# Moving three vector steps in the queues of a fused short-conv and FFN block on eight cores

## The chip, the cores and the metric

The kernel runs on all eight cores of one Trainium2 chip. Each core has a matrix engine (TensorE, PE in the rows, with PEld for its weight loads), a vector engine (VectorE, DVE), a scalar engine (ScalarE, ACT), GpSimd (POOL) and a queue that issues transfers (SyncE, SP). Each engine takes its instructions in the order in which the program lists them, and they wait for one another through semaphores. The metric is the device time of one launch in microseconds, set by the slowest of the eight cores. The cores share nothing; each works on its own 256 tokens.

## What is computed

One layer (DEPTH is 1, so the token mixer is the short gated convolution), on 2,048 tokens of width 1,024, with an FFN width of 2,816:

```
def rmsnorm(x, g):
    y = xf * lax.rsqrt(jnp.mean(xf * xf, axis=-1, keepdims=True) + RMS_EPS)
def short_conv_mixer(h, w_in, w_conv, w_out):
    b_gate, c_gate, xh = jnp.split(h @ w_in, 3, axis=-1)
    return (b_gate * causal_dwconv(c_gate * xh, w_conv)) @ w_out
def conv_ffn(h, w_up, w_conv, w_down):
    u, g = jnp.split(h @ w_up, 2, axis=-1)
    return (jax.nn.silu(causal_dwconv(u, w_conv)) * g) @ w_down

mod = silu(c) @ ada_w + ada_b              # six vectors: shift, scale, gate, twice
h = rmsnorm(x) * (1.0 + sc1) + sh1;  x = x + gt1 * short_conv_mixer(h)
h = rmsnorm(x) * (1.0 + sc2) + sh2;  x = x + gt2 * conv_ffn(h)
```

Everything is float32 to the outside.

## The kernel before

**Layout.** A core keeps its tokens along the free axis (260 columns with the halo of the two convolutions, then 258, then 256) and the features in chunks of 128 partitions: NK is 8 chunks of the model width, NF is 22 chunks of the FFN width. To get float32 accuracy from the reduced-precision matmul, every operand is split into a high and a low half, and each product is three matmuls: high weight by high value, high by low, low by high (L862, L865, L866).

**Weights.** They come in 98 units of 128x1024 (eight tiles of 128x128), in the order in which PE uses them: units 0 to 23 for the mixer's input product, 24 to 31 for its output product, 32 to 75 for the FFN's up product, the rest for the down product. SP loads a unit into one of seven buffers (`raw`). ACT copies it to the high half (`w_hi`, L418), DVE subtracts to get the low half (`w_lo`, L662), each into one of six buffers. DVE's subtraction frees the raw buffer, and so lets SP issue the load of the unit seven further on.

**The modulation vectors.** They come from 48 blocks `ada` of 128x1024, each multiplied with the conditioning vector and summed by one DVE instruction (`add_up`, L597). ACT turns the sums into `scale` (L433) and `shift` (L441 and L443).

**Steps.** From unit 8 on, the queues of ACT and DVE are written out step by step. Step s is roughly the time in which PE works on unit s. In each step DVE goes through a fixed list: the low halves of y that are due, m, x1, y, the low half of two shift columns (`make_v_shift_lo`, L706), the low half of one weight unit three ahead of PE, the `ada` block, and the low half of v. ACT has its own list: the copy of the c gate, `shift` from the `ada` block of the step before, the high half of the shift columns (L460), the squares and the high half of v for the x1 of the step, the high half of a weight unit four ahead, the tap of the convolution, and last the high half of y. Which step a piece belongs to is given by small functions (`mixer_step`, `mixer_out_step`, `ada_step`, `splits_at`, `v_shift_step`).

**y** (`make_y`, L676 to L683) is the gated convolution of chunk k, made in step 3k + 3 (k from 2 up). ACT makes its high half at that step's end (`make_y_hi`, L487). DVE makes the low half (`make_y_lo`, L687) at the start of the next step, and for the last chunk in its own step. PE starts the output product when seven low halves are there; the eighth chunk of the first three outputs is added when the last is there. In the trace y's halves are called mid_hi and mid_lo, since they share that memory, and so do those of v.

**x1** (`add_mixer`, L694) adds the gated output of the mixer to x. ACT squares it (`square`, L411) for the second norm; PE sums the squares (`sum_chunk`, L888), the first two chunks after unit 27, later ones one per unit, the last two inside and behind unit 32. **v** is x1 times the scale of the second norm; the first six outputs of the up product (units 32 to 37) are made from v and from two shift columns, before the norm is known.

**The norm.** DVE takes the mean (`take_mean`, L622, step 33), POOL raises it to the power -0.5 (L394), PE spreads the result over the partitions (`spread_rstd`, L901, half-way through unit 34), and then DVE makes h (`scale_h`, L645) and its low half (L655), two chunks per step from step 34. PE needs the eight chunks of h one after the other in unit 38.

## Time and profile before

| | |
|---|---|
| time, median of 3 runs | 328.41 us (328.29 to 330.31) |
| profiled execution, its own time | 329.78 us |
| its span, slowest core (core 6) | 328.2 us |
| span of core 7; of the six others | 326.7 us; 322.9 to 323.9 us |
| PE, PEld busy | 307.8 us (94%), 300.9 us (92%) |
| DVE, ACT, POOL busy | 246.3 us (75%), 169.6 us (52%), 4.7 us (1%) |
| HBM read | 77.69 MB, 240 GB/s over the span |

Busy shares are averages over the whole span. Matmuls are pipelined, so one lasts about 0.28 us in the rows while they start 0.12 us apart. A row of the timeline gives the start, the length, the engine, the line, what is written from what, and in square brackets the idle time of the engine before it and what ended that. A granted clock of 1.00 is 2.4 GHz for PE, and 0.50 is 1.2 GHz. The rows below are from core 7 where nothing else is said: of the two slowest cores it is the one without a long stay at the low clock, and the median run is nearer to it.

### The profile page before, as it was taken

What the parts mean: (1) busy time and instruction counts of PE and PEld (TensorE: products, weight loads), DVE (VectorE), ACT (ScalarE), POOL (GpSimd) and SP (SyncE); (2) the same over time, 40 slices, a digit from 0 to 9 for tenths busy, and PEclk for the clock granted to TensorE, in tenths of its full rate; (3) what the DMA queues carried; (4) which work ended last, traced back from release to release, by engine and by line L of the source; (5) the groups of instructions that cost most, each with busy time, mean ns of one, the idle gap of its engine ahead of it and who ended that gap; (6) DMA issues with size and microseconds to landing.
All of it is one profiled execution on the core that took longest, in us unless ns stands there. A gap on an engine that the chain in (4) does not pass through costs nothing.

```text
span 328.2 us, 7076 instructions; the slowest of 8 cores (322.9 to 328.2 us)
## 1 busy us (share of the span) xinstructions
PE 307.8 (94%) x2464; PEld 300.9 (92%) x2464; DVE 246.3 (75%) x413; ACT 169.6 (52%) x299; POOL 4.7 (1%) x10
## 2 busy tenths in 40 slices
PE   6976789999998969999999999999999999999996
PEld 3965777999997969999999999999999999999996
DVE  0788985899999999959789999977787764535510
ACT  2446544844446476747486766546464653333300
POOL 1200000000000000020000000000000000000000
PEclk9999999999999969999999999999999999999999
DMA  6999999999999999953638878786685666744000
GB/s 183 309 309 342 339 335 322 320 313 334 347 338 331 309 331 337 312 181 129 204 117 287 263 254 231 252 257 236 196 270 188 197 193 203 226 157 133 31 18 16
DMA packets 22645, 79.20 MB, mean 241 GB/s; under 512 B 2513, under 2 KB 3665, under 8 KB 22610
## 3 DMA queue, kind: packets, MB, share of 16 engines
q1 hardware_dynamic: 22610, 78.75, 74.0%
q8 instruction: 20, 0.33, 0.4%
q14 instruction: 15, 0.12, 0.2%
HBM read 77.69 MB, written 1.05 MB: 240 GB/s over the span
## 4 chain that ended last, share of the span: by engine, by line
PE 66%; DVE 14%; DMA 6%; issue 6%; ACT 4%; SPq 2%; DVEq 0%; ACTq 0%
PE ps L862 21%; PE ps L866 21%; PE ps L865 21%; DMA raw<-weights 6%; DVE ada L597 5%; DVE w_lo L662 4%; PE ps L874 2%; SPq L363 1%; PE ps L888 1%; DVE h L645 1%; DVE h_lo L655 1%; ACT w_hi L418 1%; DVE work L679 1%; DVE work L683 1%; ACT sq L450 1%
## 5 line engine op out<-in xcount | busy, mean ns | idle before, releaser
L862 PE MATMUL ps<-h_hi,w_hi 128*128 128x258 f32 (+2 forms) x472 | 133.9, 284 | 9.9 <-DVE h_lo L633 8.7
L865 PE MATMUL ps<-h_lo,w_hi 128*128 128x258 f32 (+2 forms) x472 | 133.3, 282 | 0.0
L866 PE MATMUL ps<-h_hi,w_lo 128*128 128x258 f32 (+2 forms) x472 | 133.0, 282 | 0.0
L662 DVE TENSOR_TENSOR w_lo<-raw,w_hi 128x1024 fp32r<-128x1024 f32 x95 | 114.7, 1217 | 2.9 <-ACT w_hi L418 2.7
L418 ACT ACTIVATE w_hi<-raw 128x1024 fp32r<-128x1024 f32 x95 | 99.3, 1050 | 31.4 <-PE ps L862 27.1
L862 PEld LDWEIGHTS ps<-h_hi,w_hi 128*128 128x128 f32 x472 | 89.3, 189 | 11.8 <-issue 11.8
L865 PEld LDWEIGHTS ps<-h_lo,w_hi 128*128 128x128 f32 x472 | 88.9, 188 | 0.0
L866 PEld LDWEIGHTS ps<-h_hi,w_lo 128*128 128x128 f32 x472 | 88.8, 188 | 0.0
L862 PE MATMUL ps<-mid_hi,w_hi 128*128 128x256 f32 (+2 forms) x288 | 83.1, 288 | 1.8 <-DVE mid_lo L687 1.8
L866 PE MATMUL ps<-mid_hi,w_lo 128*128 128x256 f32 (+2 forms) x288 | 82.0, 285 | 0.0
L865 PE MATMUL ps<-mid_lo,w_hi 128*128 128x256 f32 (+2 forms) x288 | 82.0, 285 | 0.0
L597 DVE SCALAR_TENSOR_TENSOR ada<-ada,cond 128x1024 f32<-128x1024 f32 x48 | 57.9, 1217 | 0.5 <-DMA ada<-ada_t 0.5
L862 PEld LDWEIGHTS ps<-mid_hi,w_hi 128*128 128x128 f32 x288 | 55.2, 192 | 2.1 <-issue 2.1
L865 PEld LDWEIGHTS ps<-mid_lo,w_hi 128*128 128x128 f32 x288 | 56.0, 195 | 0.0
L866 PEld LDWEIGHTS ps<-mid_hi,w_lo 128*128 128x128 f32 x288 | 55.2, 192 | 0.0
L753 DVE SCALAR_TENSOR_TENSOR work<-ps,gate,x 128x256 f32<-128x256 f32 x8 | 3.9, 484 | 36.3 <-PE ps L866 36.3
L512 ACT ACTIVATE work<-ps,cols_sb 128x256 f32<-128x256 f32 x19 | 8.9, 468 | 26.7 <-PE ps L866 26.7
L727 DVE SCALAR_TENSOR_TENSOR work<-ps,cols_sb,work 128x256 f32<-128x256 f32 x19 | 9.1, 481 | 11.4 <-ACT work L512 11.4
L433 ACT ACTIVATE scale<-mod_sum,scale_bias,cols_sb 128x1 f32<-128x1 f32 x16 | 6.2, 387 | 21.5 <-DVE ada L597 21.5
L516 ACT ACTIVATE work<-work 128x256 f32<-128x256 f32 x22 | 9.2, 419 | 9.0 <-DVE work L730 8.8
L852 PEld LDWEIGHTS ps<-ones 128*128 128x128 f32 x62 | 9.7, 249 | 1.5 <-issue 1.5
L730 DVE SCALAR_TENSOR_TENSOR work<-ps,cols_sb,work 128x256 f32<-128x256 f32 x19 | 9.2, 484 | 2.0
(83 smaller groups left out, 191.3 us busy)
## 6 DMA issues: line engine op xcount, KB each, us to landing
raw<-weights SPq DMA_DIRECT2D x98, 512.0 KB, 6.1
ada<-ada_t SPq DMA_DIRECT2D x48, 512.0 KB, 15.0
x<-x_t SPq DMA_DIRECT2D x2, 520.0 KB, 5.3
out_t<-work SPq DMA_DIRECT2D x8, 128.0 KB, 3.0
cols_sb<-cols SPq DMA_DIRECT2D x1, 77.5 KB, 8.5
work<-c_row SPq DMA_DIRECT2D x1, 4.0 KB
```

The costliest lines, as they stand in the source:

```text
L418: act.activation(w_hi[:, n % SPLIT, :], raw[:, n % RAW, :], ACT.Copy).then_inc(w_hi_made, 1)
L512: act.activation(z(f), u[:, HALO:N2], ACT.Copy, scale=cols[:, tap:tap + 1]).then_inc(u_tapped, 1)
L516: act.activation(z(f), z(f), ACT.Silu).then_inc(silu_made, 1)
L597: dve.scalar_tensor_tensor(out=block_of, in0=block_of, scalar=1.0, in1=cond[:], op0=ALU.mult, op1=ALU.mult, accum_out=mod_sum[:, v * NK + ...
L662: dve.tensor_tensor(w_lo[:, n % SPLIT, :], raw[:, n % RAW, :], w_hi[:, n % SPLIT, :].bitcast(F32), ALU.subtract).then_inc(w_lo_made, 1)
L727: dve.scalar_tensor_tensor(out=z(f), in0=u[:, 1:1 + OWN], scalar=tap(1), in1=z(f), op0=ALU.mult, op1=ALU.add).then_inc(u_tap1, 1)
L730: dve.scalar_tensor_tensor(out=z(f), in0=u[:, 0:OWN], scalar=tap(0), in1=z(f), op0=ALU.mult, op1=ALU.add).then_inc(convolved, 1)
L852: pe.matmul(ps[:, SUMS - 1, 0:P], ones[:], ones[:], start=True, stop=True)
L862: first = pe.matmul(out_cols, hi, v_hi, start=start, stop=False)
L865: pe.matmul(out_cols, hi, v_lo, start=False, stop=False)
L866: op = pe.matmul(out_cols, lo, v_hi, start=False, stop=stop)
L874: return pe.matmul(ps[:, o % BANKS, 0:cut.stop - cut.start], raw[:, n % RAW, tile * P:(tile + 1) * P], h_in(k)[:, cut], start=k == 0, stop ...
```

## The change

`mixer_out_step` gives one step less, so x1 moves one step to the front in DVE's queue, and with it the squares and the high half of v in ACT's queue and the low half of v at the end of DVE's step. For the y of chunks 2 to 6 the low half moves from the start of the next step into the step of y itself, behind the low half of the weights and ahead of the `ada` block. For the y of chunks 2 to 7 the high half moves ahead of ACT's work on the weights.

```
 def mixer_out_step(d):
-    return U_OUT + max(OPEN - 1, d) + 1
+    return U_OUT + max(OPEN - 1, d)
...
                         make_v_hi(d)
+                for k in range(2, NK):
+                    if mixer_step(3 * k + 2) == s:
+                        make_y_hi(k)
                 if s > TILES:
                     for n in splits_at(s):
                         split(n)
...
-                for k in range(NK):
+                for k in range(2):
                     if mixer_step(3 * k + 2) == s:
                         make_y_hi(k)
...
-                for k in range(NK - 1):
+                for k in range(2):
                     if mixer_step(3 * k + 2) == s - 1:
                         make_y_lo(k)
...
-                if mixer_step(IN_OUTS - 1) == s:
-                    make_y_lo(NK - 1)
+                for k in range(2, NK):
+                    if mixer_step(3 * k + 2) == s:
+                        make_y_lo(k)
```

No instruction is added or dropped on any engine, and the queues of PE, POOL and SP stay as they are. Lines of the changed kernel are three or four further on.

Place one: ACT's queue at steps 8 to 10. `w_hi<-raw` is the high half of a weight unit, `mid_hi<-work` that of y, `work<-ps` the copy of the c gate. Before:

```order
L418 ACTIVATE w_hi<-raw 128x1024 x2
L487 ACTIVATE mid_hi<-work 128x258 x2
L418 ACTIVATE w_hi<-raw 128x1024 x2
L487 ACTIVATE mid_hi<-work 128x258
L474 ACTIVATE work<-ps,cols_sb 128x4
```

and with the change:

```order
L418 ACTIVATE w_hi<-raw 128x1024 x2
L487 ACTIVATE mid_hi<-work 128x258 x3
L418 ACTIVATE w_hi<-raw 128x1024 x2
L474 ACTIVATE work<-ps,cols_sb 128x4
L475 ACTIVATE work<-ps 128x256
```

The high half of y of chunk 2 has moved ahead of the high halves of two weight units, 12 and 13.

Place two: DVE's queue from the three x1 on. `x<-ps,gate,x` is x1, `w_lo` the low half of a weight unit, `ada` the block of the modulation, `mid_lo<-x` the low half of v, `mid_lo<-shift` the low half of two shift columns. Before:

```order
L694 SCALAR_TENSOR_TENSOR x<-ps,gate,x 128x258 x3
L662 TENSOR_TENSOR w_lo<-raw,w_hi 128x1024
L597 SCALAR_TENSOR_TENSOR ada,mod_sum<-ada,cond 128x1024
L700 SCALAR_TENSOR_TENSOR mid_lo<-x,scale,mid_hi 128x258 x3
L694 SCALAR_TENSOR_TENSOR x<-ps,gate,x 128x258
L706 TENSOR_TENSOR mid_lo<-shift,mid_hi 128x2x2
L662 TENSOR_TENSOR w_lo<-raw,w_hi 128x1024
```

and with the change:

```order
L697 SCALAR_TENSOR_TENSOR x<-ps,gate,x 128x258 x3
L665 TENSOR_TENSOR w_lo<-raw,w_hi 128x1024
L600 SCALAR_TENSOR_TENSOR ada,mod_sum<-ada,cond 128x1024
L703 SCALAR_TENSOR_TENSOR mid_lo<-x,scale,mid_hi 128x258 x3
L697 SCALAR_TENSOR_TENSOR x<-ps,gate,x 128x258
L665 TENSOR_TENSOR w_lo<-raw,w_hi 128x1024
L600 SCALAR_TENSOR_TENSOR ada,mod_sum<-ada,cond 128x1024
L703 SCALAR_TENSOR_TENSOR mid_lo<-x,scale,mid_hi 128x258
L697 SCALAR_TENSOR_TENSOR x<-ps,gate,x 128x258
L709 TENSOR_TENSOR mid_lo<-shift,mid_hi 128x2x2
```

The weights behind the three x1 are now those of unit 29, before they were those of unit 30. Ahead of the first low half of shift columns there stood three low halves of v and one x1 behind the last `ada` block; now there stand one low half of v and one x1.

Place three: DVE's queue at the third low half of shift columns. Before:

```order
L597 SCALAR_TENSOR_TENSOR ada,mod_sum<-ada,cond 128x1024
L700 SCALAR_TENSOR_TENSOR mid_lo<-x,scale,mid_hi 128x258
L694 SCALAR_TENSOR_TENSOR x<-ps,gate,x 128x258
L706 TENSOR_TENSOR mid_lo<-shift,mid_hi 128x2x2
L662 TENSOR_TENSOR w_lo<-raw,w_hi 128x1024
```

and with the change:

```order
L600 SCALAR_TENSOR_TENSOR ada,mod_sum<-ada,cond 128x1024
L703 SCALAR_TENSOR_TENSOR mid_lo<-x,scale,mid_hi 128x258
L709 TENSOR_TENSOR mid_lo<-shift,mid_hi 128x2x2
L665 TENSOR_TENSOR w_lo<-raw,w_hi 128x1024
L600 SCALAR_TENSOR_TENSOR ada,mod_sum<-ada,cond 128x1024
```

The last x1 has left its place ahead of the shift columns.

## Rows read from the trace of the kernel before

**Rows 1.** Cores: span and mean granted clock.
```profile
core 6: 328.2 us, clock 0.990
core 7: 326.7 us, clock 0.995
```

**Rows 2.** Timeline, PE, core 7: start us, length us, what [idle before, releaser].
```profile
102.76 0.36 PE L862 MATMUL ps<-mid_hi,w_hi 128*128 128x258 f32 x1 [1.61 <-DVE mid_lo L687]
...
114.63 0.28 PE L866 MATMUL ps<-mid_hi,w_lo 128*128 128x258 f32 x1
...
117.40 1.30 PE L888 MATMUL ps<-ones,sq 128*86 128x1 f32 x12 [2.49 <-ACT sq L411]
...
133.14 0.55 PE L888 MATMUL ps<-ones,sq 128*86 128x1 f32 x6
...
141.81 0.80 PE L901 MATMUL ps<-ident,rstd_col 86*128 86x86 f32 x6
...
155.59 0.36 PE L862 MATMUL ps<-h_hi,w_hi 128*128 128x258 f32 x1 [0.33 <-DVE h_lo L655]
```

**Rows 3.** Timeline, DVE, core 7, from y of chunk 2 to y of chunk 3.
```profile
62.88 0.43 DVE L683 TENSOR_TENSOR work<-ps,work 128x258 f32<-128x258 f32 x1 [0.17 <-DVE work L679]
63.92 0.43 DVE L687 TENSOR_TENSOR mid_lo<-work,mid_hi 128x258 fp32r<-128x258 f32 x1 [0.62 <-ACT mid_hi L487]
64.27 2.35 DVE L662 TENSOR_TENSOR w_lo<-raw,w_hi 128x1024 fp32r<-128x1024 f32 x2
...
71.92 0.43 DVE L683 TENSOR_TENSOR work<-ps,work 128x258 f32<-128x258 f32 x1 [0.54 <-PE ps L866]
```

**Rows 4.** Timeline, ACT, core 7, the same steps.
```profile
60.05 1.99 ACT L418 ACTIVATE w_hi<-raw 128x1024 fp32r<-128x1024 f32 x2
63.40 0.42 ACT L487 ACTIVATE mid_hi<-work 128x258 fp32r<-128x258 f32 x1 [1.36 <-DVE work L683]
```

**Rows 5.** Timeline, DVE, core 7, around the low half of y of chunk 6.
```profile
101.05 1.22 DVE L597 SCALAR_TENSOR_TENSOR ada<-ada,cond 128x1024 f32<-128x1024 f32 x1
...
102.19 0.42 DVE L687 TENSOR_TENSOR mid_lo<-work,mid_hi 128x258 fp32r<-128x258 f32 x1
102.53 1.22 DVE L662 TENSOR_TENSOR w_lo<-raw,w_hi 128x1024 fp32r<-128x1024 f32 x1
```

**Rows 6.** Timeline, DVE, core 7, from the weights of unit 29 to h.
```profile
113.92 1.22 DVE L662 TENSOR_TENSOR w_lo<-raw,w_hi 128x1024 fp32r<-128x1024 f32 x1
...
116.20 1.27 DVE L694 SCALAR_TENSOR_TENSOR x<-ps,gate,x 128x258 f32<-128x258 f32 x3
...
119.67 1.27 DVE L700 SCALAR_TENSOR_TENSOR mid_lo<-x,scale,mid_hi 128x258 fp32r<-128x258 f32 x3
120.86 0.47 DVE L694 SCALAR_TENSOR_TENSOR x<-ps,gate,x 128x258 f32<-128x258 f32 x1
...
126.68 0.47 DVE L700 SCALAR_TENSOR_TENSOR mid_lo<-x,scale,mid_hi 128x258 fp32r<-128x258 f32 x1
...
127.83 0.17 DVE L706 TENSOR_TENSOR mid_lo<-shift,mid_hi 128x4 fp32r<-128x4 f32 x1 [0.27 <-ACT mid_hi L460]
...
138.37 0.15 DVE L622 TENSOR_SCALAR mean_sq<-ps 86x3 f32<-86x3 f32 x1
...
140.84 1.23 DVE L662 TENSOR_TENSOR w_lo<-raw,w_hi 128x1024 fp32r<-128x1024 f32 x1
142.72 0.48 DVE L645 SCALAR_TENSOR_TENSOR h<-x,scale,ps 128x258 f32<-128x258 f32 x1 [0.66 <-PE ps L901]
```

**Rows 7.** Timeline, ACT, core 7, the first square.
```profile
116.85 0.40 ACT L411 ACTIVATE sq<-x 128x258 f32<-128x258 f32 x1
```

**Rows 8.** Timeline, POOL, core 7, the power of the second norm.
```profile
138.67 1.70 POOL L394 TENSOR_TENSOR rstd_col<-mean_sq,minus_half 86x3 f32<-86x3 f32 x1 [122.96 <-DVE mean_sq L622]
```

**Rows 9.** Windows, core 7: length, busy of PE, PEld, DVE, ACT, POOL, clock, DMA, GB/s.
```profile
119.40:122.60 3.20, 3.20 (x17) 3.20 (x17) 3.20 (x9) 2.41 (x7) 0.00 (x0) 0.50 1.01 339
```

**Rows 10.** Windows, core 6, the same columns.
```profile
117.60:124.10 6.50, 6.47 (x34) 6.50 (x35) 6.50 (x13) 5.19 (x13) 0.00 (x0) 0.50 0.97 322
```

## The prediction

> **What bounds the kernel now.** I read the cores first. Cores 6 and 7 are the slow ones [rows 1], and only they set the metric. The two differ by 1.5 us. Core 6 had a stay of 6.5 us at clock 0.50 [rows 10] where core 7 had one of 3.2 us [rows 9]. The profiled execution took 329.78 us at a span of 328.2, so 1.6 us lie outside the span; core 7's 326.7 would make about 328.3 us, which is the median of 328.41. So I work on core 7 and add to the median. With core 6's longer stay the same kernel takes some 1.4 us more.
>
> Then PE's timeline, since PE is busy 94%. Between 100 and 156 us PE stands idle at three places that the change can reach [rows 2]: 1.61 us for the low half of y of chunk 6, 2.49 us for the square of the first x1, and 0.33 us for the last low half of h. From 155.59 us on no PE row shows a wait, so the end of the kernel moves by as much as that row moves. The question is what holds that row.
>
> That needs DVE's timeline. From unit 29's weights at 113.92 to the mean at 138.37 [rows 6] DVE waits for no work of PE; its only stops are two for the shift columns like the one at 127.83, with 0.27 us idle each. The chain to the end is: mean 138.37, POOL ready at 138.67 + 1.70 = 140.37 [rows 8], PE spreads at 141.81, DVE makes the first h at 142.72 after 0.66 us idle. From there to 155.59 it is one chain of DVE and ACT. PE came to its spreading 1.4 us after POOL was ready. So DVE and PE are nearly level here: PE binds by 0.66 us at the first h, and behind it stands DVE's queue.
>
> **The change part by part.**
>
> *High half of y ahead of ACT's weights, chunk 2.* ACT did the weights of units 12 and 13 at 60.05 while it waited for y; the high half of y followed at 63.40 [rows 4]. Now ACT waits for y first, and the weights start at about 63.40 + 0.33 = 63.73 (the 0.42 us row overlaps its successor by 0.09). DVE's low half of unit 12 follows an ACT row by its length and a hand-over: 1.04 us by half of the 1.99 us pair plus overlap, and 0.10 us as from 63.40 + 0.42 to 63.92 [rows 3, 4]. It starts at 64.87 instead of 64.27: 0.60 us late. DVE is full behind it, except for the 0.54 us stop at 71.92 [rows 3]. Of that, 0.17 us is the usual wait for its own result (62.88 shows it), so 0.37 us could absorb. The delay that reaches the later stage, call it L, is between 0.60 - 0.37 = 0.23 us and 0.60 us. I take 0.40 us, since the row names PE as the releaser but PE's work for that chunk should have ended some us before, so the stop may move along. A value below zero has no source here, as nothing is taken off DVE. For the later chunks ACT's weights are delayed too, to the end of the high half of y, but DVE takes that unit only after one more low half of weights, y's low half and an `ada` block, at least 1.14 + 0.34 us for the block and y's low half by the starts in [rows 5]; the high half and ACT's weights take 0.42 + 1.04, and DVE's own weights, 1.2 us, come on top of the cover. Nothing.
>
> *Low half of y in its own step.* It goes ahead of one `ada` block, 1.14 us [rows 5]. For chunk 6, which PE waits for, PE starts 1.14 us earlier and idles about 0.4 us instead of 1.61. But the last chunk's low half keeps its place in DVE's queue, so PE only waits there for what it won. Worth nothing by 111 us. No later DVE instruction moves.
>
> *x1 one step ahead.* The three x1 start at 113.92 + L instead of 116.20: 2.28 us earlier. They take 1.27 - 0.08 = 1.19 us. The square follows x1 by 0.65 us [rows 6, 7], PE by another 0.55 us [rows 2]. PE's last product row ends at 114.91, and the sum can start at 113.92 + 1.20 = 115.12: the stop of 2.49 us shrinks to 0.2, and the second square costs about as much again, hidden before in the 1.30 us of sums. The clock then has no such long rest to fall after, and 3.2 us at half speed [rows 9] are 1.6 us of work regained. PE is 2.5 + 1.6 = 4.1 us ahead and comes to its spreading at about 137.7 us.
>
> *What DVE makes of it.* DVE executes the same instructions between 113.92 and the mean. Only waits can differ. The low half of the shift columns cannot start before 1.15 us after the end of its `ada` block: 127.83 against 126.68, where the block ended and v's low half began [rows 6]. That gate goes over ACT's two shift instructions and its high half. Before, the first of these had three low halves of v (119.67 to 120.86) and an x1 (0.40) in front, 1.59 us, and no wait. Now there are one of each, 0.80 us, and a wait of 0.35 us (start against start; the rows' 0.27 us idle is the same wait, counted from the end of a row that overlaps its successor by 0.08). The second has 0.80 us before and now. The third had 0.80 us and has now only v, 0.40 us, and waits 0.75 instead of 0.35. Sum: 0.75 us more waiting. The fourth has nothing in front, before and now. So the mean moves from 138.37 to 139.12 + L, later, not earlier.
>
> *What waits for what in the new order.* x1 of chunk d now stands right behind PE's unit 24 + d. With DVE's queue as summed, x1 of chunk 7 comes at 131.8 + L, and PE, whose sum of squares behind unit 31 was at 133.14 [rows 2], has ended that unit at about 133.14 - 4.1 = 129.0 + L; DVE doesn't wait. What is queued behind x1 is the weights of three units on, 1.19 to 1.6 us later than before; unit 29's are ready at 116.5, PE takes them at 119.6. The last quarter of unit 32 needs x1 of chunk 7 and comes for it at about the same time, 132.3; a loss there ends in PE's stop below.
>
> *The chain again.* POOL is ready at 139.12 + 0.30 + 1.70 = 141.12 + L and PE spreads at 141.2 + L. DVE, after unit 37's weights (140.84 + 0.75 + L, 1.14 long), is free for h at 142.73 + L; the spreading allows it at 142.1 + L, as 142.72 followed 141.81 by 0.91. The first h was at 142.72. So it moves by L alone. PE's three gains end in a stop of 3.5 us ahead of the spreading.
>
> *The clock.* That stop, 3.5 us and then 0.6 us of tiny matmuls, is as long as the rest that now brings the clock down (2.49 us and 1.30 us of sums). The 1.61 us stop did not. I expect the fall here. PE's way from its spreading to the last k of unit 38 is 155.59 - 0.33 - 141.81 = 13.45 us, so PE would be there at 154.65 + L, 0.94 us ahead of h at 155.59 + L. A stay like core 7's loses 1.6 us, of which 0.94 are covered: 0.66 us on the path.
>
> *The loads.* Units 29 and 30 get their low halves later, by 1.19 us (three x1) and 1.6 us, and SP's loads of units 36 and 37 wait for these. Unit 37's low half is made at 140.84 [rows 6], over 20 us on: nothing. SP's `ada` loads stand behind them in its queue and are used eight blocks on; nothing. The bound of both is a delay of 1.6 us if a load were just in time, and no row shows one.
>
> Sum on core 7: 0.40 + 0.66 = +1.06 us. Onto the median: 328.41 + 1.06 = **329.5 us**, 0.3% slower; against the profiled execution's 329.78, with its long stay gone, 0.3 us less.
>
> A rule of the Trainium skill (Perfetto Trace Analysis, Identifying the Most-Contended Engine) speaks for another end: improve the engine with the highest occupancy, for TensorE by the share of its weight loads. The page of the profile gives 92% there and 75% for DVE, so by that rule PE's idle time is what to remove; that is rival B. The trace of this stretch disagrees, since DVE has no idle there but 0.54 us.
>
> **The rivals.**
>
> A, the low clock stays long (15%): as on core 6, 6.4 us, so 3.2 us of work lost, 2.3 us after the cover of 0.94. 328.41 + 0.40 + 2.3 = 331.1 us, slower. It decides itself by where PE's stop of 3.5 us lies against the clock's changes; two of eight cores had a long stay before, and only cores 6 and 7 count. It passes the 1% bound only with a second fall near 115 us.
>
> B, PE alone is the bound (5%): all 4.1 us come through, 324.3 us. It needs the mean to leave DVE's queue at about 134 us, and the queue's sum speaks against it.
>
> C, no fall of the clock at the new stop (20%): only L remains, 328.8 us.
>
> D, the shift columns are ready without a wait (10%): if the gate comes from ACT being busy and not from the `ada` block, DVE loses its two waits of 0.35 us; 328.41 + 0.40 - 0.70 = 328.1 us. A part of PE's 0.66 us could come with it, 327.5 us.
>
> The forecast itself has 45%, 329.2 to 329.8 us by the bounds of L; 5% are for what I don't see.
>
> **The numbers.** A measurement of this kernel tells about 1%, 3.3 us, from no change. All cases but B lie within: 0.90. Faster by more: 0.05 (B). Slower by more: 0.05, part of A and the unseen. The range leaves out B and the tails: 327.8 to 331.1 us.
>
> **What would show it.** In the changed profile: the first square's PE stop is under 0.5 us and the clock is 1.00 from 115 to 125; the low halves of the shift columns wait three times at about 0.3, 0.3 and 0.7 us; the mean is at 139.1 us or later on core 7; PE waits over 3 us for POOL at its spreading, and the clock falls within some us of it. If the mean comes before 138 us, my sum of DVE's queue is wrong; if the weights of unit 12 are not late, L is; if PE doesn't wait for POOL, the whole account of the bound is.

## The result, and the profile after

Timed beside each other, nine executions each, the changed kernel took 332.39 us in the median and the kernel before 329.69 us. The ratio of the times is 1.0079, with a 95% interval of 1.0047 to 1.0111: 0.8% slower, about 2.6 us. The prediction said 329.5 us, 0.3% slower, with a range up to 331.1 us. The direction is right, and the time lies outside the range.

The profiled execution took 332.39 us. On its page PE is busy for 309.2 us (93%), with 301.9 us of weight loads (91%), and DVE for 246.1 us (74%): the work is the same. On the counting: in a part of the executions of every kernel some cores have a mean granted clock of about 0.91, so the ratio leaves out the executions that this made slow, and below I compare the spans of the cores at 0.98 or more (rounded), kernel by kernel.

**The cores.** This is the view that shows the surprise. The list of cores of the changed kernel, span and mean granted clock:

```profile
core 0: 327.6 us, clock 0.994
core 1: 327.6 us, clock 0.995
core 2: 327.6 us, clock 0.995
core 3: 329.2 us, clock 0.990
core 4: 323.8 us, clock 1.000
core 5: 327.8 us, clock 0.995
core 6: 327.7 us, clock 0.995
core 7: 330.9 us, clock 0.985
```

Before, cores 0 to 5 had 322.9 to 323.9 us and only cores 6 and 7 were longer [rows 1]. Now seven cores are long, and a single one is short. Five of the six short cores became 3.7 to 5.6 us longer; core 6 is 0.5 us shorter.

**The part up to the spreading went as the prediction had it.** PE's timeline on core 7 (start, length, and in brackets the idle time before and what ended it):

```profile
103.73 0.36 PE L866 MATMUL ps<-mid_hi,w_hi 128*128 128x258 f32 x1 [0.47 <-DVE mid_lo L690]
...
112.84 0.36 PE L866 MATMUL ps<-mid_hi,w_hi 128*128 128x258 f32 x1 [1.25 <-DVE mid_lo L690]
...
117.17 1.30 PE L892 MATMUL ps<-ones,sq 128*86 128x1 f32 x12
...
143.42 1.55 PE L905 MATMUL ps<-ident,rstd_col 86*128 86x86 f32 x6 [3.01 <-POOL rstd_col L394]
```

The stop for y's low half of chunk 6 fell from 1.61 us to 0.47 us, and PE waits 1.25 us for chunk 7 instead. The stop of 2.49 us at the first square [rows 2] is gone. PE now stands still for 3.01 us ahead of its spreading.

The same stretch in DVE's timeline on core 7:

```profile
116.03 1.27 DVE L697 SCALAR_TENSOR_TENSOR x<-ps,gate,x 128x258 f32<-128x258 f32 x3
...
124.51 0.17 DVE L709 TENSOR_TENSOR mid_lo<-shift,mid_hi 128x4 fp32r<-128x4 f32 x1 [0.27 <-ACT mid_hi L460]
...
137.74 0.16 DVE L709 TENSOR_TENSOR mid_lo<-shift,mid_hi 128x4 fp32r<-128x4 f32 x1 [0.67 <-ACT mid_hi L460]
...
141.27 0.15 DVE L625 TENSOR_SCALAR mean_sq<-ps 86x3 f32<-86x3 f32 x1
...
145.09 0.48 DVE L648 SCALAR_TENSOR_TENSOR h<-x,scale,ps 128x258 f32<-128x258 f32 x1
```

The waits for the shift columns are there (0.27, 0.27 on another row, and 0.67 us), and the mean comes later. Core 7 started its work 1.5 us later than in the profile before, so I count from the first product m (the first `work<-ps,work` of DVE, at 50.63 us before and 52.13 us after). The mean was 87.74 us behind it and is now 89.14 us, so 1.40 us later; on the five other cores on which nothing had delayed it before it is 1.43 to 1.45 us.

**The clock.** These windows (length, busy time of PE, PEld, DVE, ACT and POOL with counts, clock, DMA share, GB/s) are from core 0, core 7 and core 4 of the changed kernel, in this order:

```profile
142.90:146.10 3.20, 3.20 (x17) 3.20 (x17) 2.03 (x6) 1.68 (x6) 0.00 (x0) 0.50 0.62 206
```
```profile
143.10:149.50 6.40, 6.08 (x28) 6.12 (x29) 4.58 (x10) 4.05 (x10) 0.17 (x1) 0.51 0.43 145
```
```profile
142.00:157.00 15.00, 14.41 (x116) 14.05 (x117) 13.31 (x30) 10.74 (x23) 0.00 (x0) 1.00 0.57 175
```

Behind the stop the clock falls to its lower level, 1.2 GHz, for 3.2 us on core 0 and for about 6.4 us on cores 3 and 7. On core 4 alone it doesn't fall. Core 4 is also the one short core. But a stay of 3.2 us loses 1.6 us, and core 4 is 3.8 us shorter than core 0.

**The tail.** The rest lies where nobody waits for anything. DVE adds each finished output of the down product to the result, so the distance of its starts is PE's time for one output, 66 matmuls. First two such rows of the kernel before on core 7, then on core 0:

```profile
277.39 0.49 DVE L753 SCALAR_TENSOR_TENSOR work<-ps,gate,x 128x256 f32<-128x256 f32 x1 [3.82 <-PE ps L866]
...
285.17 0.48 DVE L753 SCALAR_TENSOR_TENSOR work<-ps,gate,x 128x256 f32<-128x256 f32 x1 [3.89 <-PE ps L866]
```
```profile
275.64 0.48 DVE L753 SCALAR_TENSOR_TENSOR work<-ps,gate,x 128x256 f32<-128x256 f32 x1 [3.52 <-PE ps L866]
...
283.12 0.48 DVE L753 SCALAR_TENSOR_TENSOR work<-ps,gate,x 128x256 f32<-128x256 f32 x1 [3.59 <-PE ps L866]
```

It is 7.78 us on core 7 and 7.48 us on core 0. In the changed kernel core 0 has the longer one, and core 4 the shorter; here are core 0's rows and then core 4's:

```profile
278.30 0.48 DVE L756 SCALAR_TENSOR_TENSOR work<-ps,gate,x 128x256 f32<-128x256 f32 x1 [3.82 <-PE ps L870]
...
286.07 0.48 DVE L756 SCALAR_TENSOR_TENSOR work<-ps,gate,x 128x256 f32<-128x256 f32 x1 [3.88 <-PE ps L870]
```
```profile
276.16 0.48 DVE L756 SCALAR_TENSOR_TENSOR work<-ps,gate,x 128x256 f32<-128x256 f32 x1 [3.52 <-PE ps L870]
...
283.64 0.48 DVE L756 SCALAR_TENSOR_TENSOR work<-ps,gate,x 128x256 f32<-128x256 f32 x1 [3.59 <-PE ps L870]
```

The clock is 1.00 in both. The windows from 160 to 320 us say so, first core 0 and then core 4 of the changed kernel:

```profile
160.00:320.00 160.00, 160.00 (x1353) 160.00 (x1352) 112.99 (x177) 80.42 (x124) 0.00 (x0) 1.00 0.63 193
```
```profile
160.00:320.00 160.00, 160.00 (x1384) 160.00 (x1384) 113.08 (x178) 80.72 (x124) 0.00 (x0) 1.00 0.62 193
```

PE is busy all the time at full clock and starts 1,353 matmuls on the one core and 1,384 on the other, 31 more. So PE has **two paces**. In the down product (256 columns) the matmuls start 117.8 ns or 113.3 ns apart; in the up product ahead of it (258 and 256 columns mixed) they start 118.8 or 117 ns apart. From the last k of unit 38 to the end that is 3.6 us between cores 0 and 4 here, and 3.8 us between cores 7 and 0 of the kernel before. Ahead of unit 38 all cores of both kernels have one pace, 120.0 ns at 260 columns, and the last thing that happens before they part is PE's wait for h in that unit. The changed kernel's core 4 in PE's timeline:

```profile
155.42 0.36 PE L866 MATMUL ps<-h_hi,w_hi 128*128 128x258 f32 x1 [0.27 <-DVE h_lo L658]
...
156.33 0.36 PE L866 MATMUL ps<-h_hi,w_hi 128*128 128x258 f32 x1 [0.32 <-DVE h_lo L658]
```

Its seven other cores have no such wait: 1.6 us of work lost to the clock brings them to unit 38 after h is ready. Before, every core had the wait of 0.33 us [rows 2]; six then went fast and cores 6 and 7 didn't.

### The profile page after: what moved, and what is told of

Read it like the earlier page. It is cut to its first block, busy times and chain, and to the rows that moved or that the text cites. A ratio compares the mean times of both kernels' runs of the same rounds, so it can differ in the third digit from the quotient of the medians.

```text
span 330.9 us, 7076 instructions; the slowest of 8 cores (323.8 to 330.9 us)
## 1 busy us (share of the span) xinstructions
PE 309.2 (93%) x2464; PEld 301.9 (91%) x2464; DVE 246.1 (74%) x413; ACT 169.6 (51%) x299; POOL 4.7 (1%) x10
## 4 chain that ended last, share of the span: by engine, by line
PE 60%; DVE 14%; issue 9%; ACT 8%; DMA 7%; POOLq 1%; DVEq 0%; ACTq 0%; SPq 0%
PE ps L866 19%; PE ps L869 18%; PE ps L870 18%; DVE ada L600 5%; DMA raw<-weights 4%; DVE w_lo L665 4%; ACT w_hi L418 3%; DMA x<-x_t 3%; PE ps L878 2%; PE ps L856 1%; ACT h_hi L455 1%; PE ps L905 1%; DVE x L697 1%; ACT shift L443 1%; DVE work L682 1%
## 5 line engine op out<-in xcount | busy, mean ns | idle before, releaser
L869 PE MATMUL ps<-h_lo,w_hi 128*128 128x258 f32 (+2 forms) x472 | 133.3, 282 | 0.0
L866 PEld LDWEIGHTS ps<-mid_hi,w_hi 128*128 128x128 f32 x288 | 56.2, 195 | 2.1 <-issue 2.1
L869 PEld LDWEIGHTS ps<-mid_lo,w_hi 128*128 128x128 f32 x288 | 55.3, 192 | 0.0
L730 DVE SCALAR_TENSOR_TENSOR work<-ps,cols_sb,work 128x256 f32<-128x256 f32 x19 | 9.1, 481 | 13.1 <-ACT work L512 13.1
L856 PEld LDWEIGHTS ps<-ones 128*128 128x128 f32 x62 | 10.4, 264 | 1.5 <-issue 1.5
L487 ACT ACTIVATE mid_hi<-work 128x258 fp32r<-128x258 f32 x8 | 3.2, 417 | 16.1 <-DVE work L686 16.1
```

What stands on the lines that cost most here:

```text
L730: dve.scalar_tensor_tensor(out=z(f), in0=u[:, 1:1 + OWN], scalar=tap(1), in1=z(f), op0=ALU.mult, op1=ALU.add).then_inc(u_tap1, 1)
L856: pe.matmul(ps[:, SUMS - 1, 0:P], ones[:], ones[:], start=True, stop=True)
L866: first = pe.matmul(out_cols, hi, v_hi, start=start, stop=False)
L869: pe.matmul(out_cols, hi, v_lo, start=False, stop=False)
```

## The experiments

The theory, T1: the stop of 3 us brings the clock down; PE is late at unit 38; without a wait for h there it keeps the slower pace to the end; so nearly every core is as long as the worst two were. The rivals were that the loss comes from ACT's late weights (T2), that the pace belongs to a core or to chance (T3), and that only the clock's stay counts (T4). The mark "short" below is a span up to 326.5 us, which parts the two groups in most kernels; for the kernel before it holds for 259 of 320 cores (81%) over all the comparisons, for the changed kernel for 7 of 60 (12%).

### The two halves of the change apart

Only x1's step:

```diff
-    return U_OUT + max(OPEN - 1, d) + 1
+    return U_OUT + max(OPEN - 1, d)
```

> Only x1's step is moved; both halves of y stay where they were. Theory T1 (what costs is the chain PE ahead, stop of about 3 us at the spreading of rstd, clock at 0.50 behind it, PE late at unit 38 and without a wait there, and then the slower of PE's two paces to the end on most cores): all of it comes from x1's step, so this is as slow as the changed kernel, ratio to the kernel before 1.005 to 1.010; the stop of 1.6 us for y's low half of chunk 6 is there, the stop at the first square is gone, the stop at the spreading is 2.6 to 3.0 us; time of one output of the down product 7.77 us on six or more cores. Rival T2 (the loss comes from ACT's weights of units 12 and 13 being late): ratio 1.000 +- 0.002, and the changed kernel is slower than this by 0.4 to 3 us. Rival T3 (the pace belongs to the core or to chance, nothing of the program decides it): the cores at 7.48 us are about as many as in the kernel before, five or six of eight.

Measured: 7 of 42 cores short, the median span 328.6 us. That is the changed kernel's picture (328.0 us). The ratio in device time is 0.9948 (0.9887 to 1.0009), where T1 had 1.005 to 1.010; cores at the clock of 0.91 set the time of most executions here, in both kernels, so I go by the spans. The four profiled cores at full clock all wait 3.0 us at the spreading, have no wait in unit 38, and take the slow pace.

Only the halves of y:

```diff
+                for k in range(2, NK):
+                    if mixer_step(3 * k + 2) == s:
+                        make_y_hi(k)
...
+                for k in range(2, NK):
+                    if mixer_step(3 * k + 2) == s:
+                        make_y_lo(k)
```

> Only the two halves of y are moved; x1 keeps its old step. T1: PE's stops at the first square (2.5 us) stay, no stop of 3 us at the spreading, a wait at unit 38 of 0.3 us as before, four or more cores at 7.48 us an output in the down product: ratio to the kernel before 1.000 to 1.002 (the delay L of DVE, 0.2 to 0.6 us). T2: as slow as the changed kernel, 1.008. The x1 of chunk 0 on core 7 comes later than before by L, which this run measures.

Measured: 21 of 30 cores short, median 325.4 us, near the kernel before (81%, 324.9 us); no ratio was taken. So T2 and T3 fall: x1's step takes the short cores away, and y's doesn't. Counted from the first m, the first x1 comes 66.18 us later here and 65.57 us in the kernel before; in the kernel with x1's step alone it is 63.29 us, in the changed one 63.92 us. So the delay L is **0.61 to 0.63 us**, where I had taken 0.40. The rows that show it in the changed kernel are ACT's and DVE's on core 7. The high half of y of chunk 2 and the weights of units 12 and 13 behind it:

```profile
64.90 0.42 ACT L487 ACTIVATE mid_hi<-work 128x258 fp32r<-128x258 f32 x1 [3.26 <-DVE work L686]
65.23 1.99 ACT L418 ACTIVATE w_hi<-raw 128x1024 fp32r<-128x1024 f32 x2
```
```profile
66.37 2.36 DVE L665 TENSOR_TENSOR w_lo<-raw,w_hi 128x1024 fp32r<-128x1024 f32 x2 [0.52 <-ACT w_hi L418]
...
74.04 0.43 DVE L686 TENSOR_TENSOR work<-ps,work 128x258 f32<-128x258 f32 x1 [0.55 <-PE ps L870]
```

DVE waits 0.52 us for the weights, and its stop of 0.54 us for y of chunk 3 [rows 3] is still there with 0.55 us. It absorbed nothing, since it moved along.

### Taking the fall of the clock away

Two ways. The first does real work ahead of the spreading; the second fills the stop with matmuls that nobody needs.

```diff
-                    if i == 2 and o == 1:
+                    if i == 2 and o == 3:
                         spread_rstd(1)
```

> The changed kernel with PE's spreading of rstd two outputs of unit 34 later, 24 matmuls of 0.12 us, that is 1.45 us of work done ahead of the stop. Both theories: the stop shrinks from 3.0 us to 1.5 us, DVE's and ACT's queues keep their times, and the clock does not fall. T1: PE then comes to unit 38 some 3 us earlier and waits there for h, 2 us in all; the faster pace follows (7.48 us an output) on most cores; spans 323 to 324.5 us, as core 4 of the changed kernel, which had no fall, and the time 324 to 326 us; ratio 0.985 to 0.993, or 0.997 if one core stays at the slow pace. T3: pace as before by core or chance, two or more cores slow, spans 327: time 328 to 329, ratio 0.998 to 1.002. T4 (only the clock's stay counts): time as 328.4 + L at the most, the pace unchanged at 7.77 us.

```diff
                     if i == 2 and o == 1:
+                        for _ in range(10):
+                            pe.matmul(ps[:, RSTD, 384:512], ones[:], ones[:], start=True, stop=True)
                         spread_rstd(1)
```

> The changed kernel with ten dummy matmuls of 128 columns (ones by ones, into a part of PSUM that nothing reads) ahead of PE's spreading of rstd, about 0.25 us each by the warm-up rows, so that PE stands still for about 0.5 us instead of 3.0 us; no real work is moved. T1 (the clock's fall behind the stop makes PE late at unit 38, so no wait for h there, and without such waits the slower pace holds to the end): the clock stays at 1.00, unit 38 has two waits of about 0.3 us as on core 4 of the changed kernel, and nearly every undisturbed core takes 7.48 us an output of the down product, spans 323 to 324.5 us; ratio to the kernel before 0.99 to 1.00. Rival T5 (what made the spreading-later kernel fast was its 1.45 us of work done ahead and the longer waits, not the clock): slow pace on most cores, spans 326 to 327.5 us.

Measured: 33 of 34 cores short with the spreading later (median 324.7 us), 32 of 34 with the dummy work (324.9 us). The second is the cleaner test, since no real work moves. PE's timeline on its core 5:

```profile
140.07 2.39 PE L1017 MATMUL ps<-ones 128*128 128x128 f32 x20
143.23 0.87 PE L905 MATMUL ps<-ident,rstd_col 86*128 86x86 f32 x6 [0.77 <-POOL rstd_col L394]
...
156.64 0.36 PE L866 MATMUL ps<-h_hi,w_hi 128*128 128x258 f32 x1 [0.26 <-DVE h_lo L658]
...
157.56 0.36 PE L866 MATMUL ps<-h_hi,w_hi 128*128 128x258 f32 x1 [0.33 <-DVE h_lo L658]
```

The dummies leave 0.77 us of the stop. The clock stays at 1.00, and the two waits in unit 38 are those of core 4 of the changed kernel. All four profiled cores at full clock go fast. T4 falls: a fall of 3.2 us costs 1.6 us in PE's work, and these cores end 4.1 us earlier than an ordinary core of the changed kernel, counted from the first m. The last k of unit 38 comes only 0.54 us earlier (105.64 against 106.18 us); the rest is the pace behind it. The device time of the spreading-later kernel's one execution with all cores above 0.98 was 326.94 us; no ratio was taken.

### Is it the clock, or the wait in unit 38?

In both of these the clock stay and the missing waits went together. This one delays h by making DVE stand still behind the mean, and leaves the rest of the changed kernel as it is:

```diff
                     take_mean(1)
+                    dve.wait_ge(rstd_made, 2)
```

> The changed kernel with one more wait: DVE waits right behind its mean until POOL has made rstd, so DVE's queue and with it every h of unit 38 come about 1.1 us later, while POOL takes 0.85 us instead of 1.70 us and PE's stop at the spreading is 2.15 us instead of 3.0 us. T1 (waits in unit 38 set PE's pace to the end): PE waits there again, once to three times, 0.5 to 1.2 us in all, even on cores whose clock falls; 8 of 10 undisturbed cores take the fast pace, and their spans are 324.5 to 325.5 us, 3 us shorter than most of the changed kernel's 328 although h is later: ratio to before 0.998 to 1.004. Rival T2 (the clock and DVE's delay alone count): spans 328 to 329 us, 1 us longer than in the changed kernel, and short spans on 1 to 2 of 10.

Measured: the ratio to the kernel before is 1.004 (0.9997 to 1.0082), an interval that overlaps the changed kernel's. The median span is 326.7 us, and 35 of 38 cores are at or below 328 us (33 of 60 in the changed kernel); 17 are at or below the mark of 326.5 us. I had expected 324.5 to 325.5 us; h came 1.26 us later instead of 1.1, and the cores started up to 2 us late in that session. All four profiled cores at full clock wait three times in unit 38 and go fast. Core 5 is the one to read, as only there the clock fell. A window of it, and PE's timeline:

```profile
143.00:149.00 6.00, 5.88 (x37) 5.91 (x38) 3.60 (x8) 2.79 (x8) 0.00 (x0) 0.72 0.60 197
```
```profile
143.12 0.87 PE L906 MATMUL ps<-ident,rstd_col 86*128 86x86 f32 x6 [2.15 <-POOL rstd_col L394]
...
157.67 0.36 PE L867 MATMUL ps<-h_hi,w_hi 128*128 128x258 f32 x1 [0.25 <-DVE h_lo L658]
...
158.66 0.36 PE L867 MATMUL ps<-h_hi,w_hi 128*128 128x258 f32 x1 [0.39 <-DVE h_lo L658]
...
159.58 0.36 PE L867 MATMUL ps<-h_hi,w_hi 128*128 128x258 f32 x1 [0.33 <-DVE h_lo L658]
```

The clock is at its lower level for about half of that window, PE waits three times in unit 38 all the same, and one output of the down product then takes 7.48 us. The remaining 167.3 us from the last wait to the end are those of the changed kernel's core 4 (167.5 us). So a kernel whose h is later has shorter cores; in device time that isn't shown. On cores at full clock it is the waits, and not the clock's fall, that go with the fast pace.

### Is it what is waited for, or where?

PE waits for its own last matmul, which needs no data, once ahead of unit 39 and once ahead of the last k of unit 38, the place of the wait for h. The rows show such a wait without an idle time: the next matmul starts 0.43 us behind the one before instead of 0.12 us.

```diff
+                if o == V_OUTS + 1:
+                    pe.wait_ge(chunk_done, up_chunk(V_OUTS))
```

> The changed kernel with one more wait on PE: ahead of unit 39 it waits for its own last matmul of unit 38, 0.2 to 0.4 us idle, no data needed. T1 in its narrow form (any short wait of PE at this place sets the faster pace): six or more cores at 7.48 us an output of the down product instead of one, spans 324 to 325 us, ratio to the kernel before 0.985 to 0.995. T1 in its wide form (it must be DVE's h that is waited for, or a wait within a product) and T3: 7.77 us stays on most cores, spans 0.3 us longer than in the changed kernel, ratio 1.008 to 1.010.

```diff
+                    if o == V_OUTS and k == NK - 1:
+                        pe.wait_ge(own_done, 1)
-                    up_product(U_UP + o, o, k, k)
+                    op = up_product(U_UP + o, o, k, k)
+                    if o == V_OUTS and k == NK - 2:
+                        op.then_inc(own_done, 1)
```

> The changed kernel with PE's wait for its own matmul ahead of the last k of unit 38 instead of at the start of unit 39: the place at which the kernel before waits for the last low half of h. T8 (the place of the stop in the sequence decides, not what it waits for): the fast pace on about as many cores as in the kernel before, 0.6 to 0.9 of the undisturbed ones, spans 324.5 us; ratio to before 0.99 to 1.00. T9 (what it waits for, or how long, decides): 0.1 to 0.2 of the cores as with the wait ahead of unit 39, spans 328 us.

Measured: ahead of unit 39, 7 of 52 cores short, median 329.6 us, ratio 1.011 (1.0014 to 1.0206). Counted from the first m, a slow core ends 0.3 to 0.4 us later than in the changed kernel, so the wait only adds its length. In the profile one of six cores at full clock went fast. Ahead of the last k of unit 38, 12 of 18 cores short, median 325.9 us and none over 327.7. Both profiled cores at full clock went fast, with the clock's fall in front as before; their spans of 327.0 and 327.4 us lie over the mark. PE's rows at that wait on core 0, and two windows of the same core:

```profile
159.16 0.28 PE L871 MATMUL ps<-h_hi,w_lo 128*128 128x258 f32 x1
159.59 0.36 PE L867 MATMUL ps<-h_hi,w_hi 128*128 128x258 f32 x1
```
```profile
143.00:150.00 7.00, 6.91 (x34) 6.94 (x35) 5.39 (x13) 4.51 (x11) 0.00 (x0) 0.55 0.55 188
160.00:320.00 160.00, 160.00 (x1384) 160.00 (x1383) 113.45 (x178) 82.08 (x126) 0.00 (x0) 1.00 0.65 194
```

The same wait helps in one place and not in the other, so the place decides, not the data. The same wait ahead of unit 39 in the kernel before:

> The kernel before with PE's wait for its own last matmul of unit 38 ahead of unit 39. In the kernel before, 79% of the undisturbed cores have the short spans (fast pace), set at their one wait of 0.33 us for h in unit 38; in the changed kernel with this same extra wait 14% had. T6 (every stop sets the pace anew, and this one sets it badly): the share of short spans falls to 10 to 30%, most spans 327 to 328. T7 (a stop can only help, or only a stop inside unit 38 counts): the share stays at 0.7 to 0.9, spans 0.3 us longer than before.

Measured: 7 of 12 short, median 325.9 us. Of the four profiled cores at full clock, each with its 0.33 us wait for h in unit 38, two were fast and two slow. Twelve cores don't tell 58% from 81%, so this one is inconclusive.

Over all the profiles, cores at full clock, by what PE waits for in unit 38 (own matmuls apart): no wait, 17 of 17 slow. One wait of about 0.33 us, 11 of 15 fast in the kernel before and the one with the halves of y alone. Two or three waits, 43 of 46 fast. What it is in the engine that a wait there sets right, no run shows.

Cores listed at 0.91 don't follow this. On the profiled ones the clock is 0.81 through unit 38 and for tens of us behind it, and 1.00 later on. Here is core 0 of the kernel with x1's step alone:

```profile
156.00:166.00 10.00, 10.00 (x77) 10.00 (x77) 8.04 (x24) 5.09 (x11) 0.00 (x0) 0.81 0.54 165
```

It had no wait in unit 38 and none later, and yet an output of its down product takes 7.48 us. So did all ten such cores without a wait there: four in this kernel, two in the control below, four with the dummy work. A wait in unit 38 is therefore not the only way to the fast pace.

The changed kernel once more, beside other experiments, as a control against the session and the chip:

> The changed kernel unaltered, beside the same runs of the kernel before as the two others, on whatever chip this is. T1: 1 to 2 of 10 undisturbed cores have short spans (323.5 us), the others 327.5 to 331 us. T3 (chance or the chip decides): the share is that of the kernel before on this chip, 8 of 10.

Measured: 9 of 56 short, median 328.8 us, against 82 of 104 (79%) of the kernel before in the same session; ratio 1.0149 (1.0069 to 1.0229). As the whole cause, chance and chip are ruled out.

### A version that uses it

DVE's queue decides how early h is, so I took its waits away: the mean one low half of weights earlier, and the low halves of the shift columns behind those of the weights, on top of the later spreading. The cut shows only the order of the calls, without the loops around them:

```diff
-                    make_v_shift_lo(i)       # ahead of split and mean
-                    split(n)
-                    take_mean(1)
+                    take_mean(1)
+                    split(n)
+                    make_v_shift_lo(i)
```

> The spreading-later kernel with two swaps in DVE's queue: the mean one low half of weights (1.13 us) earlier, and the low halves of the shift columns behind the weights' low half instead of ahead (takes DVE's waits of 0.27, 0.67 and 1.07 us away). T1 with DVE's queue as the bound up to unit 38: the mean comes 2.07 us earlier, of which the spreading can use 1.7 us until PE comes to it; the first h is 2.0 us earlier, PE still waits for h in unit 38 (1.3 us in all), the fast pace stays on 9 of 10 undisturbed cores, and spans are 1.7 to 2.0 us under those of the spreading-later kernel: 322.5 to 323; ratio to before 0.98 to 0.99. Rival (PE's own work is the bound from the spreading on): spans as in the spreading-later kernel, the waits at unit 38 gone, and with them the fast pace: 327.

Measured: 26 of 30 short, median 323.5 us, 1.2 us under the spreading-later kernel instead of 1.7 to 2.0. The mean is 2.72 us earlier, more than expected, but PE still stopped for POOL. POOL's one instruction, 1.70 to 1.75 us in the profiles up to there [rows 8], took 3.98 us on four cores and 2.84 us on four others. Three waits in unit 38 didn't always help either: two of six cores stayed slow. I put an `ada` block back between the mean and the weights (again only the order of the calls).

```diff
                     take_mean(1)
-                    split(n)                 # unit 36
                 for j in blocks:
                     add_up(j)
+                for n in late:
+                    split(n)
```

> As the mean-and-shift kernel, but the low half of weights that stood right behind the mean in DVE's queue goes behind the `ada` block that follows. There POOL's 86x3 power took 2.84 or 3.98 us instead of 1.70 us, one or two DVE instructions of 1.14 us longer, and PE stood still 1.3 us for it. T10 (a TENSOR_TENSOR of DVE on 1024 columns beside POOL's start holds POOL up, an `ada` block does not): POOL takes 1.70 us again, PE comes to the spreading without a stop or with under 0.3 us, the first h is 1.5 us earlier than there; two or three waits for h in unit 38 with 0.9 us in all, fast pace on 8 of 10 undisturbed cores, spans of these 321.8 to 322.5 us, ratio to before 0.98 to 0.99 where no core falls into the slow pace. Rival T11 (POOL is held up by any DVE instruction that follows within its time): POOL 2.84 us or more, spans 323.

Measured: T10 failed. POOL took 4.0 us on six cores and 1.7 to 1.8 us on two. Median span 323.6 us. POOL's row and the DVE rows beside it on core 4:

```profile
138.84 4.00 POOL L394 TENSOR_TENSOR rstd_col<-mean_sq,minus_half 86x3 f32<-86x3 f32 x1 [122.45 <-DVE mean_sq L625]
```
```profile
138.61 1.21 DVE L600 SCALAR_TENSOR_TENSOR ada<-ada,cond 128x1024 f32<-128x1024 f32 x1
139.75 0.08 DVE L600 DVE_READ_ACCUMULATOR ada<-ada,cond 128x1 f32 x1
139.75 2.35 DVE L665 TENSOR_TENSOR w_lo<-raw,w_hi 128x1024 fp32r<-128x1024 f32 x2
142.03 0.17 DVE L709 TENSOR_TENSOR mid_lo<-shift,mid_hi 128x4 fp32r<-128x4 f32 x1
```

POOL ended at 142.84, 0.74 us behind the end of the two low halves of weights (139.75 + 2.35 = 142.10), where DVE has only a tiny instruction left. In the kernel before it ended at 140.37 [rows 8], 0.7 us behind the end of an `ada` block at 139.66, where DVE happened to stand still for the shift columns. DVE need not stand still, though. On core 2 of the ada-between kernel POOL ended at 139.15 + 1.70 = 140.85, in the middle of two low halves of weights, and again 0.7 us behind the end of an `ada` block:

```profile
139.15 1.70 POOL L394 TENSOR_TENSOR rstd_col<-mean_sq,minus_half 86x3 f32<-86x3 f32 x1 [122.46 <-DVE mean_sq L625]
```
```profile
138.92 1.22 DVE L600 SCALAR_TENSOR_TENSOR ada<-ada,cond 128x1024 f32<-128x1024 f32 x1
140.06 2.36 DVE L665 TENSOR_TENSOR w_lo<-raw,w_hi 128x1024 fp32r<-128x1024 f32 x2
```

So POOL doesn't need 1.70 us: it waits for the end of a DVE instruction, the first, the second or the third, and ends 0.6 to 0.75 us behind it. The Trainium skill (SBUF — State Buffer, SBUF: two separate sides) says that DVE and GpSimd share one pair of ports under an exclusive lock, held for a whole instruction by whichever starts first, where DVE reads two SBUF inputs and GpSimd reads SBUF too. The trace agrees in that POOL always ends behind the end of such a DVE instruction. It doesn't show DVE held up in return: the two low halves of core 2 take 2.36 us with 0.79 us of POOL's row beside them, and 2.35 us on core 4. Nor does it show why POOL is passed over for two instructions on core 4 and for none on core 2.

The same kernel with only x1's step moved (both halves of y as before), which saves L:

> As the ada-between kernel, but both halves of y in the places of the kernel before: only x1's step is moved. The delay L of DVE that the high half of y of chunk 2 brings (0.61 to 0.64 us by the starts of the first x1 against the first product of c, in the runs of the two halves of the change) goes away: mean, first h and end 0.6 us earlier than in the ada-between kernel, spans of fast undisturbed cores 321.2 to 321.9 us, if DVE's queue still sets the end; nothing, if PE's own work does. Share of fast cores 8 of 10 by T1; fewer if the waits in unit 38 go.

Measured: 40 of 42 short, median 322.9 us, 0.7 us under the ada-between kernel: the expected 0.6 us. One execution had all cores above 0.98 and took 325.55 us; five such of the kernel before lay between 326.95 and 331.11 us.

Then the POOL theory, put to the test in this last kernel by making DVE wait behind its mean until rstd is made:

```diff
                     take_mean(1)
+                    dve.wait_ge(rstd_made, 2)
```

> As the ada-between kernel with only x1's step moved, and DVE now waits right behind its mean until POOL has made rstd. T12 (POOL's power needs a stretch of 0.75 to 0.85 us in which DVE stands still: its rows ended 0.7 to 0.75 us behind a DVE instruction's end in every trace, and took 0.85 us on the one core where DVE happened to stand still at once): POOL's row takes 0.85 us on all undisturbed cores, DVE loses about 1.2 us there and waits no more for the first h, PE comes to its spreading without a stop, two or three waits for h in unit 38, fast pace on 8 to 9 of 10 undisturbed cores, and their spans lie at 321.3 to 322 us, without the 323 to 324 of cores on which POOL took 4.0 us. Rival T13 (POOL's time of 1.7 to 4.0 us is its own or set by something else): 1.7 us or more here, and the 1.2 to 2 us that DVE stands still come on top: spans 323 to 325 us.

Measured: POOL took 0.85 us on all eight cores. POOL on core 2, and DVE behind the mean there:

```profile
136.78 0.85 POOL L394 TENSOR_TENSOR rstd_col<-mean_sq,minus_half 86x3 f32<-86x3 f32 x1 [121.54 <-DVE mean_sq L622]
```
```profile
137.81 1.23 DVE L597 SCALAR_TENSOR_TENSOR ada<-ada,cond 128x1024 f32<-128x1024 f32 x1 [1.18 <-POOL rstd_col L394]
```

48 of 48 cores were short, and the median was 322.4 us. T12 held for POOL and for the pace; the spans, 321.6 to 324.2 us, reach higher than the 321.3 to 322 us expected. The repeat:

> The kernel of the POOL-gap run unaltered, for its time against the kernel before. T1 and T12: all undisturbed cores at the fast pace, spans 321.5 to 324.5 us, as in 48 of 48 there; device time of an undisturbed execution 325 to 326.5 us against 327 to 330 us of the kernel before, ratio 0.985 to 0.993.

Measured: 28 of 28 short, median 322.4 us again. But no execution of either run had all cores above 0.98, and the device time was set by cores at 0.91: ratio 1.0077 (1.0003 to 1.0151), where I had expected 0.985 to 0.993. On cores at full clock the median span is 2.5 us below that of the kernel before and 5.6 us below that of the changed one. In device time no gain is shown: the cores at 0.91 were no earlier than the kernel before's (medians of about 332.0 and 331.6 us in the repeat).

## Why the prediction was off, point by point

**The step that failed**: "Cores 6 and 7 are the slow ones [rows 1], and only they set the metric." I took two spans of one profile for a property of two cores. Over 320 core spans of the kernel before, 61 are long, and every core number has some. The two were the cores on which the fast pace of the tail had not set in. The view that would have told it was at hand: PE busy all the way from 156 us at clock 1.00 and yet core 7 is 3.5 us longer than core 0, with the rows of the down product 7.78 us against 7.48 us apart. I followed the chain only to 155.59 us, where waits end, and took "the end moves by as much as that row moves" for granted. That holds only at one pace.

On a slow core the sum was nearly right. The ordinary slow core took 326.7 us before (core 7) and takes 327.6 us now; counted from the first m that is +1.15 us where I had +1.06. Luck had a part in it: L was 0.2 us too small, and what the clock's stay left on the path was 0.54 us and not 0.66. What I missed is that almost every core is now slow. The slowest of eight is then drawn from seven or eight slow cores instead of one or two, with all their late starts and long stays at the low clock. Core 7 of the profile had both: it started 1.5 us late, and its clock stayed low for 6.4 us, 1.6 us of work more than core 0. That makes 330.9 us. Rival A had this mechanism and 331.1 us, by the argument that only two cores count; with eight it is the ordinary case. How much of the 2.6 us is the one or the other, I haven't separated.

**L**: taken as 0.40 us between bounds of 0.23 and 0.60; measured 0.61 to 0.63 us. The upper bound was the right value; the stop that I let absorb 0.20 us moves along with DVE.

**The low half of y**: right. The stop of chunk 6 is 0.47 us (forecast 0.4), and PE waits for chunk 7 instead.

**x1 earlier, the first square**: right. No stop there and clock 1.00.

**The shift columns**: right. Waits of 0.27, 0.27 and 0.67 us in the rows, where I had written 0.35, 0.35 and 0.75 start against start. The mean comes 0.80 us later with x1's step alone (forecast 0.75), and 1.44 us with L.

**The stop of 3.5 us and the fall of the clock**: the stop is 3.01 us (forecast 3.5), and the clock fell on seven of eight cores. Rivals C (no fall) and D (no wait for the columns) are out by this, and so is B: with its work done early, PE gained nothing, as DVE's queue set h.

**The cover of 0.94 us at unit 38**: right in size, and it was the harmful part. On core 4, where the clock didn't fall, the two waits make 0.91 us, taken from start to start. I counted the wait for h as idle time that PE could use up for nothing. Using it up went with the loss of the fast pace, 3.6 to 3.8 us on a core.

## What to carry to other kernels

Where two cores with the same program differ at the same granted clock, measure the distance of the matmuls' starts in the stretch without waits before naming a core slow; and give what a change does to each of the eight cores, since the metric is their maximum. A short wait of the bound engine isn't always idle time to remove: here the last waits of PE ahead of 165 us of gapless matmuls went with 1.5 to 4% more pace at full clock. And a place in DVE's queue may be what POOL needs; closing it up made POOL's 1.70 us into 4.0.

## What the runs showed of the hardware

PE has two paces in a gapless stream of 128x128 fp32 matmuls at full granted clock: 113.3 and 117.8 ns from start to start at 256 columns, 117 and 118.8 ns at a mix of 258 and 256. The profiled cores kept the one that they had behind unit 38 to the end, over some 165 us. At full clock PE stayed slow wherever it had come without a stop through unit 38 and the start of unit 39 (17 of 17), and went fast behind two or more stops inside unit 38 on 43 of 46 cores. A stop one unit later did it on one core of six. Cores that were at a clock of 0.81 there, with matmuls 133.3 ns apart, show the same two paces once the clock is back at 1.00, and ten of ten went fast without any stop. What makes the difference is open.

POOL's 86x3 power takes 0.85 us when DVE stands still, and 1.7, 2.84 or 4.0 us beside a queue of DVE instructions of 1.14 us that read two operands from SBUF. It ends 0.6 to 0.75 us behind the end of one of them, also where DVE goes straight on.
